# Moving the late modulation products out of the DeltaNet rounds into other stages of both layers

**Profile.** One profiled execution on the slowest core, in us unless ns is written; L12 is line 12 of the kernel. 1 busy time (PEld: TensorE's weight loads), 2 busy tenths in 40 slices (PEclk: granted clock), 3 DMA queues, 4 the chain that ended last, 5 costly groups with the idle time before them and its releaser, 6 DMA issues. The chain is left out here.

```text
span 2820.2 us, 48293 instructions
## 1 busy us (share of the span) xinstructions
PE 2468.2 (88%) x20678; PEld 2023.6 (72%) x20679; DVE 951.9 (34%) x1682; ACT 723.1 (26%) x1156; POOL 286.3 (10%) x454
## 2 busy tenths in 40 slices
PE   5999678997799999997998589784999999999992
PEld 4555468886689999984555488674988444899992
DVE  1633244453342222223650366532121000222225
ACT  1142252223332112212233322423121000222224
POOL 3300011110120000010000022112011000111102
PEclk8999888897899999998999799895999999999996
DMA  8212016554122222311221000012665232999983
GB/s 213 58 54 60 27 50 177 141 145 105 53 75 83 82 61 76 95 33 30 60 60 45 5 7 3 5 57 86 194 190 171 75 90 67 238 274 268 252 239 118
DMA packets 535285, 290.43 MB, mean 103 GB/s; under 512 B 22226, under 2 KB 528436, under 8 KB 535091
## 3 DMA queue, kind: packets, MB, share of 16 engines
q1 hardware_dynamic: 519280, 265.32, 34.7%
q0 software_dynamic: 15520, 22.11, 2.4%
q10 hardware_dynamic: 291, 0.10, 0.0%
HBM read 289.56 MB, written 29.36 MB: 113 GB/s over the span
## 5 line engine op out<-in xcount | busy, mean ns | idle before, releaser
L2457 PE MATMUL psum<-h_after,ring 128*128 128x128 f32 (+3 forms) x2816 | 480.0, 334 | 12.2 <-ACT h_after L2524 6.5
L2457 PEld LDWEIGHTS psum<-h_after,ring 128*128 128x128 f32 x2816 | 393.9, 195 | 98.2 <-issue 95.9
L688 PE MATMUL psum<-h_after,ring 128*128 128x512 f32 (+1 forms) x832 | 229.3, 438 | 15.4 <-PEq L515 15.4
L2473 PE MATMUL psum<-u_closing,ring 128*128 128x128 f32 (+3 forms) x1408 | 236.8, 330 | 0.3 <-DMA ring<-in_moe_w_down_dram 0.3
L688 PE MATMUL psum<-h_first,ring 128*128 128x512 f32 (+1 forms) x832 | 228.0, 436 | 5.0 <-PEq L515 5.0
L2473 PEld LDWEIGHTS psum<-u_closing,ring 128*128 128x128 f32 x1408 | 193.7, 191 | 42.6 <-issue 42.3
L688 PEld LDWEIGHTS psum<-h_after,ring 128*128 128x128 f32 x832 | 127.4, 193 | 117.1 <-issue 116.6
L2605 DVE TENSOR_TENSOR u_closing<-work_closing,psum 128x640 f32<-128x640 f32 x88 | 72.2, 821 | 404.7 <-PE psum L2457 401.8
L688 PEld LDWEIGHTS psum<-h_first,ring 128*128 128x128 f32 x832 | 126.7, 192 | 105.9 <-issue 105.5
L1845 PE MATMUL psum<-ffn_trunk_high,ffn_weights_high 128*128 128x320 f32 x704 | 162.3, 312 | 17.2 <-DVE ffn_trunk_low L2246 17.1
L1845 PE MATMUL psum<-ffn_trunk_low,ffn_weights_high 128*128 128x320 f32 x704 | 161.3, 310 | 0.0
(11 more groups left out here) (566 smaller groups left out, 3744.4 us busy)
## 6 DMA issues: line engine op xcount, KB each, us to landing
ring<-in_w_ada_dram SPq DMA_DIRECT2D x96, 512.0 KB, 7.2
ring<-in_moe_w_gate_dram SPq DMA_DIRECT2D x88, 512.0 KB, 4.7
ring<-in_moe_w_up_dram SPq DMA_DIRECT2D x88, 512.0 KB, 4.7
ring<-in_moe_w_down_dram SPq DMA_DIRECT2D x64, 704.0 KB, 7.1
ring<-in_w_in_dram SPq DMA_DIRECT2D x52, 512.0 KB, 3.7
ring<-in_ffn_w_gate_dram SPq DMA_DIRECT2D x22, 512.0 KB, 3.8
ring<-in_ffn_w_up_dram SPq DMA_DIRECT2D x22, 512.0 KB, 3.7
ring<-in_ffn_w_down_dram SPq DMA_DIRECT2D x16, 704.0 KB, 4.6
```

Of the source, the lines that this page charges most:

```text
L688: ins = nc.tensor.matmul(psum[0:m, n % 4, c0:c1], w[:, k, :], h[:, k, c0:c1], start=(k == 0), stop=(k == KD - 1))
L2457: ins = nc.tensor.matmul(psum[:, i % 4, c0:c1], w[:, k, :], h[:, k, c0:c1], start=(k == 0), stop=(k == KD - 1))
L2473: ins = nc.tensor.matmul(psum[:, m % 4, c0:c1], w[:, k, :], hidden[k][:, c0:c1], start=(k == 0), stop=(k == FT - 1))
```

**Old kernel.**

| what | value |
|---|---|
| time, median of 3 | 2825.65 us (2818.18 to 2826.16) |
| the profiled execution's own time | 2821.91 us |
| its span | 2820.2 us |
| PE busy | 2468.2 us (88%) |
| PEld busy (weight loads) | 2023.6 us (72%) |
| DVE busy | 951.9 us (34%) |
| ACT busy | 723.1 us (26%) |
| DMA moved | 290.43 MB, mean 103 GB/s |

**Computes.**

```python
mod = SiLU(cond) @ w_ada[l] + b_ada[l]          # w_ada[l]: 1024 x 6144, cond: c_ctx or c
sh1, sc1, g1, sh2, sc2, g2 = jnp.split(mod, 6, axis=-1)
m, st_gla, st_gdn = _mixer(x * (1 + sc1) + sh1, p, s0_gla, s0_gdn, latent)
x = _layer_norm(ALPHA * x + g1 * m, p['ln1_g'], p['ln1_b'])
f = ffn(x * (1 + sc2) + sh2)                    # dense SwiGLU in layer 0, top 2 of 8 experts in layer 1
x = _layer_norm(ALPHA * x + g2 * f, p['ln2_g'], p['ln2_b'])
```

**Change tried.** The 20 late groups are taken out of the rounds. `LATE_PLAN` gives ten stages two groups each: in both layers the GLA states, the GLA norm, the DeltaNet's preparation (`gdn`) and the DeltaNet norm, and in layer 0 both `close` stages. The stream has the blocks of `w_ada` in front of the output projection of each layer and behind the output projection and the feed-forward part of layer 0. Each block now has a column group of its own: its eight products sum over k in PSUM, and four blocks share the same 128 columns of a bank. So ScalarE copies 128x128 in place of 128x512, and one product turns the group in place of four. The results use columns of banks 5 and 7, for which the updates of the GLA states are laid into other banks.

```diff
+        LATE_PLAN = (("mixing", 0, dict(states=2, gla_norm=2, gdn=2, gdn_norm=2)),
+                     ("closing1", 0, dict(closing1=2)), ("closing2", 0, dict(closing2=2)),
+                     ("mixing", 1, dict(states=2, gla_norm=2, gdn=2, gdn_norm=2)))
...
-            if l == 0:
-                blocks = [(a["w_ada"][i], m * P, P, KD) for i, m in ada_blocks[EARLY:]]
-                parts["late"] = (sum(map(len, stream)), len(blocks))
-                stream.append(blocks)
+            late_part("mixing", l)
             blocks = [(a["w_out"][l], m * P, P, KD) for m in range(KD)]
             parts["out", l] = (sum(map(len, stream)), len(blocks))
             stream.append(blocks)
+            late_part("closing1", l)
...
+        class LateModulations:
...
+            def load(self, sp, l, name):
+                for g in self.place(l, name):
+                    for n in range(late_base[g], late_base[g] + PER):
+                        if n + RING < len(flat):
+                            load_block(sp, n + RING)
+
+            def region(self, g):
+                return bank(5 + 2 * (g % 2))
+
+            def products(self, pe, g):
+
+                if g >= 2:
+                    pe.wait_ge(self.kept.sem, self.kept.at(g - 1))
+                blocks = []
+                for i in range(PER):
+                    block_landed(pe, late_base[g] + i)
+                    blocks.append(ring_view((late_base[g] + i) % RING, KD))
+                for k in range(KD):
+                    for i, w in enumerate(blocks):
+                        ins = nc.tensor.matmul(self.region(g)[i * CG:(i + 1) * CG, 512 - P:512], cond[:, k, :], w[:, k, :],
+                                               start=(k == 0), stop=(k == KD - 1), skip_group_check=True)
+                        if k == KD - 1:
+                            ins.then_inc(ring_used.sem, ring_used.up())
...
+                nc.scalar.activation(ada_rows[:, g % 2, :], self.region(g)[:, 512 - P:512], ACT.Copy)\
+                    .then_inc(self.kept.sem, self.kept.up())
...
+                nc.tensor.matmul(self.region(g)[:, 352:352 + 2 * PER], ada_rows[:, g % 2, :],
+                                 ident[:].rearrange("p (i c) -> p i c", c=CG)[:, :, 0:2], start=True, stop=True)\
+                    .then_inc(self.turned.sem, self.turned.up())
...
# GLA states, TensorE, behind the updates
+                    for g in later:
+                        late.products(pe, g)
+                        if g > later[0]:
+                            late.turn(pe, g - 1)
+                    for g in later[-1:]:
+                        late.turn(pe, g)
...
# gated_norm, TensorE
+                    for g in here[:1]:
+                        late.products(pe, g)
                     for j in range(J):
                         pe.wait_ge(scalar_done.sem, scalar_done.at(j + 1))
                         for c0, c1 in SHORT:
                             ins = nc.tensor.matmul(psum[:, j, c0:c1], head_sum[:], tmp[:, j, c0:c1], start=True, stop=True)
                         ins.then_inc(tensor_done.sem, tensor_done.up())
+                    for g in here[1:]:
+                        late.products(pe, g)
+                        late.turn(pe, g - 1)
+                        late.turn(pe, g)
...
# gdn, TensorE, behind its norm's products
+                    for i, group in enumerate(here):
+                        pe.wait_ge(norm_scalar_step.sem, norm_scalar_step.at(8 + i))
+                        late.products(pe, group)
+                    for group in here:
+                        late.turn(pe, group)
...
# gdn_chunks, TensorE, in level b of a round (ScalarE's keep and VectorE's add go likewise)
-                            if b - 1 in LATE:
-                                late.turn(pe, r * len(LATE) + LATE[b - 1])
-                            if b in LATE:
-                                late.products(pe, r * len(LATE) + LATE[b])
...
# close, TensorE
+                    for g in here[:1]:
+                        late.products(pe, g)
                     for c0, c1 in SHORT:
                         ins = nc.tensor.matmul(psum[:, 0, c0:c1], mean_d[:], x_sum[:, c0:c1], start=True, stop=True)
                     ins.then_inc(tensor_done.sem, tensor_done.up())
...
+                    for g in here[1:]:
+                        late.products(pe, g)
+                        late.turn(pe, g - 1)
+                        late.turn(pe, g)
```

More of the change, by code:

```diff
@@ L160, in trunk_kernel @@
         eps_col = sb("eps_col", [P, 2])
+        ada_rows = sb("ada_rows", [P, 2, P])
         resets = sb("resets", [P, T])
@@ L229, in trunk_kernel, with late_part @@
         ada_blocks = [(l, m) for l in range(DEPTH) for m in range(6 * KD)]
+        LATE_PLAN = (("mixing", 0, dict(states=2, gla_norm=2, gdn=2, gdn_norm=2)),
+                     ("closing1", 0, dict(closing1=2)), ("closing2", 0, dict(closing2=2)),
+                     ("mixing", 1, dict(states=2, gla_norm=2, gdn=2, gdn_norm=2)))
+        late_in, late_base = {}, []
+        for _, at_layer, counts in LATE_PLAN:
+            for place, n in counts.items():
+                first = sum(map(len, late_in.values()))
+                late_in[place, at_layer] = list(range(first, first + n))
+        assert EARLY + PER * sum(map(len, late_in.values())) == len(ada_blocks)
+        def late_part(part, l):
+            groups = sum(sum(counts.values()) for name, at_layer, counts in LATE_PLAN if (name, at_layer) == (part, l))
+            first = EARLY + PER * len(late_base)
+            start_at = sum(map(len, stream))
+            parts[part, l] = (start_at, PER * groups)
+            stream.append([(a["w_ada"][i], m * P, P, KD) for i, m in ada_blocks[first:first + PER * groups]])
+            late_base.extend(start_at + PER * i for i in range(groups))
         for l in range(DEPTH):
@@ L247, in trunk_kernel @@
             stream.append([None] * count)
+            late_part("closing2", l)
         flat = [b for part in stream for b in part]
@@ L484, in add, with __init__, place, keep @@
                     .then_inc(self.added.sem, self.added.up())
+        class LateModulations:
+            def __init__(self):
+                self.kept, self.turned, self.added = (sem(f"late_{n}") for n in ("kept", "turned", "added"))
+            def place(self, l, name):
+                return late_in.get((name, l), [])
+            def load(self, sp, l, name):
[18 more added lines that the diff above has]
+                            ins.then_inc(ring_used.sem, ring_used.up())
+            def keep(self, act, g):
+                act.wait_ge(ring_used.sem, ring_used.at(late_base[g] + PER))
+                if g >= 2:
+                    act.wait_ge(self.turned.sem, self.turned.at(g - 1))
+                nc.scalar.activation(ada_rows[:, g % 2, :], self.region(g)[:, 512 - P:512], ACT.Copy)\
+                    .then_inc(self.kept.sem, self.kept.up())
+            def turn(self, pe, g):
+                pe.wait_ge(self.kept.sem, self.kept.at(g + 1))
+                if g >= 2:
+                    pe.wait_ge(self.added.sem, self.added.at(g - 1))
+                nc.tensor.matmul(self.region(g)[:, 352:352 + 2 * PER], ada_rows[:, g % 2, :],
+                                 ident[:].rearrange("p (i c) -> p i c", c=CG)[:, :, 0:2], start=True, stop=True)\
+                    .then_inc(self.turned.sem, self.turned.up())
+            def add(self, dve, g):
+                i, m = ada_blocks[EARLY + g * PER]
+                dve.wait_ge(self.turned.sem, self.turned.at(g + 1))
+                nc.vector.scalar_tensor_tensor(
+                    out=mods[i][:, m:m + PER, :],
+                    in0=self.region(g)[:, 352:352 + 2 * PER].rearrange("p (m s) -> p m s", s=2),
+                    scalar=1.0 if m // KD in (1, 4) else 0.0,
+                    in1=pa[:, i, m:m + PER].unsqueeze(2).to_broadcast([P, PER, 2]), op0=ALU.add, op1=ALU.add)\
+                    .then_inc(self.added.sem, self.added.up())
@@ L486, in trunk_kernel @@
+        late = LateModulations()
         small_landed = {}
@@ L979, in update @@
             def update(i, n):
-                c = (n % 2) * 512 + (n // 2) * DK
-                return psum[:, i, c:c + DK]
+                at = i * (NCH // 2) + n // 2
+                c = at % 8 * DK
+                return bank(((0, 1, 2), (3, 4, 6))[n % 2][at // 8])[:, c:c + DK]
+            later = late.place(l, "states")
             orders = {0: (list(range(CC)), list(range(CC, NCH))), 1: (list(range(CC))[::-1], list(range(CC, NCH))[::-1])}
@@ L989, in _ @@
                                          .then_inc(state_in.sem, state_in.up(16))
+                    late.load(sp, l, "states")
                     sp.wait_ge(states.sem, states.at(4 + 4 * NCH - 4))
@@ L1007, in _ @@
                         ins.then_inc(updates.sem, updates.up())
+                    for g in later:
[4 more added lines that the diff above has]
```

(52 more changed lines are left out.)

**Outcome.** New time over old: 0.9906, so faster.

| what | value |
|---|---|
| time after, median of 4 | 2795.19 us (2784.02 to 2801.27) |
| time before beside it, median of 4 | 2823.81 us (2818.18 to 2826.16) |
| ratio of the times | 0.9906, 95% interval 0.9877 to 0.9934 |
| the profiled execution's own time, after | 2798.65 us |
| its span | 2796.9 us |

The change takes 28.6 us off, where 64 were predicted.

What follows compares the result with a forecast made beforehand. The prediction took TensorE to bound layer 0's rounds (busy 93%), and its idle time to hide part of the moved groups. Sum: 2825.65 - 92 + 28, about 2762 us, 8 times in 10 between 2742 and 2786 us.

Steps and rivals of the forecast that it cites:

- the late groups were on the path of layer 0's rounds and their removal gives 92 us: Layer 0's five DeltaNet rounds: late products found no gap in TensorE, 4.6 us a group; removal gives back about 92 us.
- the states stage would hide both groups at 0 to 1 us: GLA states, both layers: TensorE's 12.6 us idle should hide two groups wanting about 9 us; 0 to 1 us each.
- each norm and preparation would cost 2 to 4 us: Six norm and preparation stages: groups only partly hidden, two of eight blocks loaded late; 2 to 4 us added each.
- each close would cost 4 to 5 us: Layer 0's two close stages: one group goes ahead of the product the chain waits for; 4 to 5 us added each.
- the term of 28 us: Ten stages taking two late groups each: states, norms, preparations and closes together cost again about 28 us.
- its way to a loss: Ten stages: pauses hide nothing, every group waits for its 512 KB blocks, 190 us added, ending at 2924 us; slower 0.02.

**Why the gain was less than half of the one predicted.**

**The main cause** is the way the late blocks are loaded. Each of the ten stages that took late groups uses eight blocks of 512 KB and the ring has six slots, so in the states, norms and preparations the second group waits for two loads that can only be issued once the first group is done (5.6, 5.9 and 4.1 us in the states, the preparation and the GLA norm of layer 0). Behind that group SyncE issues four more loads in the same stage, which ends only when they are issued (3.9 us). In the GLA states the output of the states is issued behind them too, and takes 3.4 to 5.2 us to land in place of 1.6. The ten stages grew by 55.3 us together. With two of the second group's blocks fetched ahead, and the two loads that the group then sets free issued one stage later, the same placement with the same products took 2753.7 us in place of 2795.2, and the six stages of states, GLA norm and preparation stood 4.3 us above what they took before the change, in place of 47.2 (all ten stages: 11.0 in place of 55.3).

**That the late groups were on the path of layer 0's rounds and their removal gives 92 us: right.** The five rounds went from 275.2 to 182.7 us, 92.5 us. That it is this close is in part luck, as the same code took 181.6 to 192.6 us for its five rounds in the profiles of this study, at granted clocks of 0.99 to 0.92. The reading of two stages with the same code, one with the groups and one without, carried this term.

**That the states stage would hide both groups at 0 to 1 us: wrong, and the largest miss.** It grew by 10.1 us in layer 0 and 10.4 in layer 1. The 12.6 us that TensorE was idle were there, and the two groups with their turns and additions did end 3 us after the scan. But the stage was measured on TensorE alone. Its end is the landing of the states' output, which SyncE issues, and SyncE was given eight loads ahead of it. With four of these moved behind the stage it fell from 25.3 to 16.6 us, though the second group ran no sooner. With two blocks fetched ahead instead, both groups ended before the scan, but six loads stood ahead of the output, and the stage took 20.3 us.

**That each norm and preparation would cost 2 to 4 us: right for the DeltaNet norms (2.5 and 2.9), too low for the GLA norms (5.4 and 4.6) and the preparations (8.3 and 8.4).** The prediction named the two blocks that are loaded late, and gave them no time of their own. TensorE's idle time, 7.5 us in the preparation, was set against 9 us of products, but what had to fit was a group of 2 us, a wait of 5.9, a group of 3.6 and 3.9 us of issues.

**That each close would cost 4 to 5 us: too high.** They grew by 1.5 and 1.4 us. The first group does stand ahead of the chain, for 2.56 us here, but TensorE then comes to the close's own products at a better clock: in the first close 32 of them took 10.88 us before the change, at a granted clock of 0.85 (754 to 767 us), and 8.92 after it, at 1.00 (692 to 701 us). Before and after:

```profile
753.82 10.88 PE L1792 MATMUL psum<-u_closing,mean_d 128*128 128x512 f32 x32 [1.68 <-ACT u_closing L1812]
```

```profile
685.50 2.56 PE L533 MATMUL psum<-ring,cond 128*32 128x128 f32 x64 [3.38 <-PEq L1994]
687.98 2.38 PE L1905 MATMUL psum<-x_sum,mean_d 128*128 128x512 f32 x4
692.05 8.92 PE L1910 MATMUL psum<-u_closing,mean_d 128*128 128x512 f32 x32 [1.68 <-ACT u_closing L1938]
```

**The step that failed** is thus the term of 28 us for what the ten stages would cost again, and in it the 0 to 1 us for each states stage above all: they cost 55.3. The sum counted products against idle time, and put the second group's wait and SyncE's issues and output at nothing of their own. The prediction did name, as its way to a loss, that every group waits for its blocks; the runs show this wait, but only for the second group of a states, norm or preparation stage, and with part of it hidden.

**What stays open.** The other stages up to the end of layer 1's projection differ by 4.5 us in sum (92.5 - 55.3 - 4.5 = 32.7, the 1883.3 - 1850.6 us found). The rest of the program, layer 1's `close`, the routing and the experts, has no late groups. It took 936.9 us in the profiled execution before and 946.4 after (1.7 us of the difference in the `close`); in the kernels with the loads issued later, with two blocks ahead and with both it took 946.5, 940.0 and 943.9 us. One execution of the kernel before was profiled, and its times spread by more (2803.49 to 2829.89 us), so whether the change has a part in these 9.5 us isn't shown.

**What to carry to other kernels.**

Idle time of the engine that does the work is only one bound on what fits into a pause: list for that stage what the new work must fetch, how much of it can already be there, and who issues it. Work moved into short stages wants its data fetched at least one stage earlier; a buffer that is two blocks short costs a landing time in each stage that has nothing to hide it. And what the issuing engine does last in a stage can end the stage: issues for later stages go to the front of the next one, and an output that someone waits for goes ahead of them.

On fetching earlier the Trainium skill has a rule: "DMA: Bandwidth & Descriptors", in "Rules for kernel authors", says to issue a DMA early, compute, and wait for it late. The trace agrees: in the GLA states the two missing loads are issued when the first group ends, TensorE has nothing to compute in between, and it waits 5.55 us.

**What the runs showed of the hardware that was not expected.**

**Issuing a load is not short when several follow one another.** In the states stage after the change the issues of four loads of 512 KB took 0.38, 0.58, 0.65 and 1.99 us, and the loads landed 3.8 to 7.3 us after their issue, 1.7 to 1.8 us apart; the four small state outputs behind the next four loads took 3.43 us to issue in place of 1.77. The Trainium skill, "DMA: Bandwidth & Descriptors", in "Issuing engines are not separate DMA queues", calls the time to initiate a DMA usually small beside the DMA itself. Here it was not always small: the fourth issue, 1.99 us, was over a quarter of the 7.3 us to its landing, and four issues in a row at a stage's end were on the path.

**The loads alone want more than a short stage has.** At 1.8 us a block eight blocks are about 14 us (an estimate from the landings above), and the GLA norm took 11.4 us before the change. With two blocks fetched in earlier stages and two of the loads issued in the next one it took 11.8 us: part of the transfers then runs in its neighbours.

**The wait is paid twice.** A group of products took 1.95 us when TensorE came to it from other products and 3.64 us behind a wait of 5.93 us for a load, both in the preparation of layer 0, a factor of 1.9. The granted clock was 1.00 over the first of them, the full clock of 2.4 GHz, and 0.50 over the second, the half clock of 1.2:

```profile
core 0: us, PE busy (x) PEld busy (x) DVE busy (x) ACT busy (x) POOL busy (x), PEclk, DMA share, GB/s
396.90:398.90 2.00, 1.96 (x64) 1.69 (x64) 0.00 (x0) 1.97 (x3) 0.00 (x0) 1.00 0.00 0
404.80:408.50 3.70, 3.67 (x65) 3.32 (x65) 0.00 (x0) 0.00 (x0) 0.00 (x0) 0.50 0.84 203
```

The Trainium skill, "TensorE: Matmul & The Clock Gate", in "Loop structure matters more than you think", shows matmuls behind a long wait for a DMA as running at the low clock; the two groups agree with it.

**Products put ahead of others can pay for part of themselves,** as the 32 products of the first close did (10.88 us before the change, 8.92 behind a late group). How busy TensorE was just before goes with it. The 20 products that turn k and v to rows in layer 0 took 4.45 us after the change, behind a pause of 3.3 us, and 2.37 us behind a late group and a pause of 0.5 us, in the kernel that issues four loads one stage later:

```profile
395.55 0.91 PE L558 MATMUL psum<-ident,ada_rows 128*128 128x8 f32 x4
396.98 2.37 PE L1389 MATMUL psum<-ident,u_first 128*128 128x128 f32 x20 [0.53 <-PEq L1294]
```

With two blocks fetched ahead as well, the pause just before them was also 0.5 us but they took 3.70 us: TensorE had been idle for 3.3 of the 4.1 us before them, as the group ended earlier.
